# Modulation rows: eight products in the setup and sixteen in the mixer's first steps, and score rounds that alternate row halves and banks

## The chip, the cores and the metric

The kernel runs on one core of a Trainium2 chip. The metric is the device time of one execution in microseconds. TensorE is PE in the profile, VectorE DVE, ScalarE ACT, GpSimd POOL, and SyncE, which issues most DMAs, SP.

## What is computed

One layer of a streaming encoder trunk over a sample of 64 rows and a prompt of 2048 rows, width D = 1024. Each of the two sequences has its own conditioning vector `c`, from which six modulation rows are made:

```python
mod = jax.nn.silu(c) @ w_ada + b_ada                     # w_ada: 1024 x 6144, 24 MB
sh1, sc1, g1, sh2, sc2, g2 = jnp.split(mod, 6, -1)
h = x * (1 + sc1) + sh1
proj = h @ w_in                                          # 1024 x 1792: q, k, v, a, g
attn = window_attention(q, k, v, bias, sinks)            # 8 heads of 64, 2 key heads, window 128
conv = silu(layer_norm(depthwise_conv31(a * sigmoid(g)))) # 512 channels
mix = concat([attn, conv]) @ w_out                       # 1024 x 1024
x = layer_norm(ALPHA * x + (1 + g1) * mix, ln1_g, ln1_b)
h2 = x * (1 + sc2) + sh2
ff = hierarchical_moe(h2)                                # 16 experts, 2 per row
x = layer_norm(ALPHA * x + (1 + g2) * ff, ln2_g, ln2_b)
```

All is float32. The outputs are the new rows, the last keys and values and the last inputs of the convolution.

## The kernel before

It has five stages, one after the other: `setup`, `mix`, `route`, `experts` and `finish`. A barrier of all engines ends the setup. The change touches the first two.

**Setup.** `w_ada` is read in 12 chunks (`ADA_CHUNKS`) of 512 columns, 2 MB each, into a ring of three buffers. For each chunk TensorE multiplies with `c_silu` as the stationary operand (128 rows by the 2 sequences) in 8 steps of the contraction (L419); a float32 product runs as two passes, so 16 passes a chunk. VectorE copies the 2 x 512 result (L451), TensorE transposes it (L410), and at the end VectorE adds `b_ada`, makes the rows that the later stages want (L455 to L468), and TensorE and ScalarE bring them into rows, which SP stores in DRAM as `vec_rows` (L306). Beside this ScalarE and VectorE split w_in (8 pieces of 128x1792) and w_out (8 pieces of 128x1024) into a high and a low float16 part, `hi` by ScalarE (L370) and `lo` by VectorE (L445), through a ring of three buffers `raw_weights`. ScalarE starts on the pieces when it has the bias table of the attention, which goes once through DRAM (L366). The engines run in order, so VectorE's copies of the chunks and its pieces stand in one fixed order.

**Mixer.** 17 tiles of 128 rows, tile 0 being the sample's 64 rows. It is a software pipeline written out by hand: in step i, tile i is projected (lag 0), tile i-1 has its attention and its convolution (lag 1, `j1`), tile i-2 its output product (`j2`), tile i-3 its layer norm and router logits (`j3`). Steps 0 to 3 are unrolled, steps 4 to 15 are a loop over two steps, and the rest is unrolled again. Each engine has a `step(i)` with its work in a fixed order, and semaphores between them. TensorE's order in a step: transpose of `y`, score rounds 0 and 1, projection q, transpose of `y_tok` (the "z" turn), projection kv, score rounds 2 and 3, transposes of q and k, projections g and a, transposes of h2 and router product, the four p transposes with their products with v, transposes of `gate` and of the next tile's `x_h`, output product, transpose of `o_tok`. VectorE's order: taps 0 to 9 of the convolution (4 instructions a tap, L964 and L969), statistics of `y`, score rounds 0 and 1 (L985), taps, statistics of the norm, taps, rounds 2 and 3, taps, the gate (L1059), taps, and the low part of the next tile's transposed input, `hT_lo` (L1078).

A score round r takes two heads of the same key head `s = r // 2`: it contracts over the 64 rows `s*HD:(s+1)*HD` of `qT` and `kT`, and both heads' results lie in one PSUM bank:

```python
s = r // 2
for e in range(2):
    g = (2 * r + e) % GROUP
    mm = pe.matmul(score[r % 2][:n, e, lo:hi], qT[s * HD:(s + 1) * HD, p, g, :n],
                   M["kT"][s * HD:(s + 1) * HD, p, lo:hi], start=True, stop=True)
```

The mixer's SP queue begins with the load of tile 0's `x_h` and of the five `rows` out of `vec_rows`; POOL then modulates `x_h` (L718 and L720), and TensorE transposes it (L1089, names `turn<-ident,x_h`).

## Time and profile before

| | us |
|---|---|
| time, median of 3 runs | 1636.15 (1628.01 to 1651.61) |
| the profiled execution | 1632.99 |
| its span | 1631.2 |
| TensorE busy | 1398.7 (86%) |
| VectorE busy | 1300.8 (80%) |
| ScalarE busy | 795.6 (49%) |
| GpSimd busy | 533.2 (33%) |

The span runs from the first to the last instruction of the program. Setup and mixer lie between 0 and about 905 us, the routing and the experts behind them. TensorE's 86% is a mean over stages: the mixer's slices are all at nine tenths or more.

### The profile page before, as it was taken

The page shows a single profiled execution, that of the slowest core. Times are in us where ns is not written, and L with a number is a line of the kernel's source. Part 1 is how long each engine was busy: PE and PEld are TensorE (multiplying, and loading weights), DVE is VectorE, ACT ScalarE, POOL GpSimd, SP SyncE. Part 2 cuts the span into 40 slices and gives each one's busy share as a digit, 9 for nine tenths or more (in the row PEclk, how much of TensorE's full clock was granted, in tenths as well). Part 3 has the DMA queues.
Part 4 walks back from the last instruction along what each step waited for, and adds up shares of the span by engine and source line. Part 5 has one row for each costly group of instructions (what it writes and reads, how often), then busy time and mean ns, then how long its engine had stood idle before and what let it go on. Part 6 is the DMA issues. An engine that isn't in the chain of part 4 may idle for free. (4 is left out here: it accounts for less than half of the span.)

```text
span 1631.2 us, 25759 instructions
## 1 busy us (share of the span) xinstructions
PE 1398.7 (86%) x7082; PEld 774.3 (47%) x7082; DVE 1300.8 (80%) x3336; ACT 795.6 (49%) x1443; POOL 533.2 (33%) x388
## 2 busy tenths in 40 slices
PE   5987899999999999999997643899999999997565
PEld 1113555666656666666665322444444454443221
DVE  0521999989989898989999126899989999995588
ACT  0411344444344434444443200788888888885122
POOL 0002024455544344445544430122222222220653
PEclk9998899999999999999997665899999999998798
DMA  9955002111110111111111128557996322232897
GB/s 323 399 218 170 16 1 79 53 53 52 52 51 28 39 52 39 52 52 52 39 43 41 39 87 287 185 201 266 333 346 256 117 104 103 104 114 99 233 331 245
DMA packets 90720, 218.28 MB, mean 134 GB/s; under 512 B 8034, under 2 KB 42758, under 8 KB 88591
## 3 DMA queue, kind: packets, MB, share of 16 engines
q1 hardware_dynamic: 65554, 136.25, 23.3%
q0 software_dynamic: 11808, 43.00, 8.8%
q10 hardware_dynamic: 13277, 38.20, 6.0%
q14 instruction: 61, 0.50, 0.1%
q8 instruction: 20, 0.33, 0.1%
HBM read 165.90 MB, written 51.56 MB: 133 GB/s over the span
## 5 line engine op out<-in xcount | busy, mean ns | idle before, releaser
L969 DVE SCALAR_TENSOR_TENSOR y_sum<-uT,w_dw_cols,y_sum 128x128 f32<-128x128 f32 (+1 forms) x1972 | 511.2, 344 | 0.0
L1690 DVE SCALAR_TENSOR_TENSOR w_gate_up_lo<-w_gate_up_ring,w_gate_up_hi 128x2048 f16<-128x2048 f16 x96 | 219.4, 2287 | 35.0 <-ACT w_gate_up_hi L1612 35.0
L1612 ACT ACTIVATE w_gate_up_hi<-w_gate_up_ring 128x2048 f16 x96 | 182.8, 1907 | 60.4 <-SPq L1570 39.5
L1096 PE MATMUL bank<-w_in_hi,hT_hi 128*128 128x512 f16 (+3 forms) x544 | 193.9, 356 | 1.1 <-DVE hT_lo L1078 1.1
L1096 PE MATMUL bank<-w_in_lo,hT_hi 128*128 128x512 f16 (+3 forms) x544 | 193.6, 356 | 0.0
L1096 PE MATMUL bank<-w_in_hi,hT_lo 128*128 128x512 f16 (+3 forms) x544 | 193.2, 355 | 0.0
L1593 POOL COPY slot_index<-slot_token 128x1 int32 (+1 forms) x48 | 57.0, 1188 | 350.1 <-PE eturn L1754 307.5
L1733 PE MATMUL ps_up<-w_gate_up_hi,slot_rowsT_hi 128*128 128x512 f16 x384 | 147.2, 383 | 21.8 <-DVE slot_rowsT_lo L1715 21.8
L1733 PE MATMUL ps_up<-w_gate_up_lo,slot_rowsT_hi 128*128 128x512 f16 x384 | 146.8, 382 | 0.0
L1733 PE MATMUL ps_up<-w_gate_up_hi,slot_rowsT_lo 128*128 128x512 f16 x384 | 146.7, 382 | 0.0
L727 POOL TENSOR_TENSOR y_small<-y_small,mhalf 128x1 f32<-128x1 f32 (+1 forms) x17 | 9.3, 549 | 364.3 <-DVE y_small L1000 364.3
L1721 DVE SCALAR_TENSOR_TENSOR w_down_lo<-w_down_ring,w_down_hi 128x2048 f16<-128x2048 f16 x48 | 109.7, 2286 | 7.4 <-ACT w_down_hi L1666 7.4
L1096 PE MATMUL bank<-w_out_hi,mixT_hi 128*128 128x512 f16 (+1 forms) x272 | 104.9, 386 | 0.4 <-DVE logits L1064 0.4
L1096 PE MATMUL bank<-w_out_lo,mixT_hi 128*128 128x512 f16 (+1 forms) x272 | 104.7, 385 | 0.0
L1096 PE MATMUL bank<-w_out_hi,mixT_lo 128*128 128x512 f16 (+1 forms) x272 | 104.6, 384 | 0.0
L903 ACT COPY pT<-turn 128x512 f32<-128x512 f32 x60 | 33.8, 587 | 127.1 <-PE turn L1089 127.1
L419 PE MATMUL ps_mod<-w_ada_ring,c_silu 128*2 128x512 f32 x192 | 87.4, 610 | 8.3 <-DVE c_silu L434 4.3
L1666 ACT ACTIVATE w_down_hi<-w_down_ring 128x2048 f16 x48 | 91.8, 1911 | 4.9 <-issue 1.7
L1949 PE MATMUL ps_v<-expert_pick,ident 128*128 128x512 f32 (+1 forms) x68 | 42.3, 707 | 42.2 <-DVE expert_pick L1900 42.2
L1096 PEld LDWEIGHTS bank<-w_in_hi,hT_hi 128*128 128x128 f16 (+1 forms) x544 | 53.9, 99 | 51.6 <-ACT v L803 4.1
L940 ACT CAST mixT_hi<-turn 128x512 f16<-128x512 f32 (+1 forms) x17 | 9.7, 573 | 140.6 <-PE turn L1089 140.6
L1096 PEld LDWEIGHTS bank<-w_in_hi,hT_lo 128*128 128x128 f16 (+1 forms) x544 | 54.0, 99 | 50.4 <-issue 1.8
(256 smaller groups left out, 2935.9 us busy)
## 6 DMA issues: line engine op xcount, KB each, us to landing
w_ada_ring<-in_w_ada SPq DMA_DIRECT2D x12, 2048.0 KB, 14.7
expert_rows<-out_rows ACTq DMA_DIRECT2D x48, 512.0 KB, 2.7
w_gate_up_ring<-in_w_gate SPq DMA_DIRECT2D x16, 1024.0 KB, 8.7
w_gate_up_ring<-in_w_up SPq DMA_DIRECT2D x16, 1024.0 KB, 12.0
w_down_ring<-in_w_down SPq DMA_DIRECT2D x16, 1024.0 KB, 12.9
x_h<-in_x_prompt SPq DMA_DIRECT2D x16, 512.0 KB
x_res<-in_x_prompt SPq DMA_DIRECT2D x16, 512.0 KB, 3.3
hidden<-h SPq DMA_DIRECT2D x16, 512.0 KB, 2.6
```

The costliest lines, as they stand in the source:

```text
L419: mm = pe.matmul(ps_mod[c % 2][:], c_silu[:, k:16:KD], w_ada[:, c % ADA_RING, k, :], start=(k == 0), stop=(k == KD - 1))
L903: last = act.copy(pT[:, f % 2].rearrange("p h k q -> p (h k) q"), w[:, :, :])
L940: act.copy(mixT[0][:, 0:4, :n], turn_bank("o", 0)[:, :, :n]).then_inc(oT_hi_ready, 1)
L969: dve.scalar_tensor_tensor(total, u, w, y_sum[:, c, :n], ALU.mult, ALU.add).then_inc(taps_done, 1)
L1096: mm = pe.matmul(out, x[xp][:, k, :n], w[wp][:, k, cols], start=(k == 0 and wp == xp), stop=(k == KD - 1 and xp == 1))
L1593: pool.tensor_copy(index[:, c:c + 1], K["slot_token"][:, tile_at(j)]).then_inc(index_ready, 1)
L1612: act.activation(gate_up_parts[0][:, at, k:k + KD // 2, :, :].rearrange("p k a n -> p (k a n)"), w_gate_up[:, bass.ds(b, 1), k:k + KD // 2 ...
L1666: act.activation(down_parts[0][:, c, :, :].rearrange("p k n -> p (k n)"), w_down[:, bass.ds(b, 1), :, :].rearrange("p b k n -> p (b k n)") ...
L1690: dve.scalar_tensor_tensor(flat[1], w_gate_up[:, bass.ds(b, 1), k, :, :].rearrange("p b k a n -> p (b k a n)"), W_SCALE, flat[0], ALU.mult ...
L1721: dve.scalar_tensor_tensor(flat[1], w_down[:, bass.ds(b, 1), :, :].rearrange("p b k n -> p (b k n)"), W_SCALE, flat[0], ALU.mult, ALU.subt ...
L1733: mm = pe.matmul(out, x, w, start=(k == 0 and xp == wp), stop=(k == blocks - 1 and xp == 1))
L1949: pe.matmul(ps_v[b][h][:n, :], ident[:n, :n], picked[:n, pb, cols], start=False, stop=True).then_inc(added, 1)
```

## The change

Five things:

1. The setup makes two of the six modulation rows, shift and scale of the first norm, by eight products of 256 columns. The stationary operand is now `c_tiled`, 128 columns wide: the sample's vector 64 times and the prompt's 64 times, so that a product's result lies broadcast over the partitions, and VectorE adds it to the broadcast `b_ada` in `rows` in one instruction. The transposes are gone. POOL modulates tile 0 in the setup.
2. The other four rows are made by sixteen products in the mixer, in eight slots of two: in step 0 slots 0 and 1, in step 1 slots 2 to 4, in step 2 slots 5 to 7. A slot stands in one of three places of the step: "scores" (after projection kv), "router" (before the p transposes) and "turned" (after the transposes of `x_h`). The products write the score banks; VectorE has to empty them before the next score rounds.
3. Their chunks of `w_ada`, 1 MB each, go through two buffers, in memory (`late`) that later holds `v1`, `n1`, `h2` and `h2T`; `c_tiled` lies in `x_res`.
4. The prompt's rows and the last row for the final stage are stored to `vec_rows` from inside the mixer.
5. A score round r takes head r of both key heads. Its two products contract over different 64 rows and write different banks. Rounds 0 and 1 are waited for together, as are 2 and 3.

```diff
-ADA_CHUNKS = 12
-ADA_COLS = 6 * D // ADA_CHUNKS
+ADA_COLS = 256
+ADA_QUARTERS = D // ADA_COLS
+ADA_FIRST = 2 * ADA_QUARTERS
+ADA_LATER = [(v, q) for v in (2, 3, 4, 5) for q in range(ADA_QUARTERS)]
+ADA_SLOTS = {"scores": {0: 0, 1: 2, 2: 5}, "router": {1: 3, 2: 6}, "turned": {0: 1, 1: 4, 2: 7}}
...
+                dve.wait_ge(b_rows_loaded, 32)
+                for h in range(ADA_FIRST):
+                    v, q = divmod(h, ADA_QUARTERS)
+                    dve.wait_ge(ada_done, h + 1)
+                    part = M["rows"][:, 1 - v, q * ADA_COLS:(q + 1) * ADA_COLS]
+                    dve.scalar_tensor_tensor(part, ps_mod[h % 2][:, 0:ADA_COLS], 1.0 * v, part, ALU.add, ALU.add).then_inc(mod_ready, 1)
+                    rest(h)
+                for i in range(ADA_FIRST, len(pieces)):
+                    rest(i)
...
+                    if is_tile(i, 0):
+                        for h in range(2, 6):
+                            load_ada(h)
+                    if is_tile(i, 1):
+                        sp.wait_ge(gate_row_ready, 1)
+                        sp.dma_start(vec_rows[2, 0:1, :], rows[SMP:SMP + 1, 2, :]).then_inc(mod_stored, 16)
+                        for h in range(6, 12):
+                            load_ada(h)
+                        load_last(0)
...
+                def use_ada(h):
+
+                    v, q = ADA_LATER[h]
+                    cols, acc = slice(q * ADA_COLS, (q + 1) * ADA_COLS), score[h % 2][:, 0, :]
+                    dve.wait_ge(ada_done, h + 1)
...
+                    elif v == 4:
+                        dve.scalar_tensor_tensor(rows[:, 3, cols], acc, 1.0, rows[:, 3, cols], ALU.add, ALU.add).then_inc(shifted, 1)
+                        dve.wait_ge(shifted, 3 * q + 1)
+                        dve.tensor_tensor(acc, rows[:, 3, cols], ln1_rows[:, 1, cols], ALU.mult).then_inc(shifted, 1)
+                        dve.wait_ge(shifted, 3 * q + 2)
+                        dve.wait_ge(ada_used, h - ADA_QUARTERS + 1)
+                        dve.tensor_tensor(rows[:, 3, cols], rows[:, 3, cols], ln1_rows[:, 0, cols], ALU.mult).then_inc(shifted, 1)
+                        dve.tensor_tensor(rows[:, 4, cols], acc, rows[:, 4, cols], ALU.add).then_inc(ada_used, 1)
...
-                    if r >= 2 or not is_tile(j, 0):
-                        pe.wait_ge(scores_used, count(4, j, r - 1))
-                    s = r // 2
-                    for e in range(2):
-                        g = (2 * r + e) % GROUP
-                        mm = pe.matmul(score[r % 2][:n, e, lo:hi], qT[s * HD:(s + 1) * HD, p, g, :n],
+                    if r == 2 or r == 0 and not is_tile(j, 0):
+                        pe.wait_ge(scores_used, count(4, j, r))
+                    for s in range(KV):
+                        mm = pe.matmul(score[s][:n, r % 2, lo:hi], qT[s * HD:(s + 1) * HD, p, r, :n],
                                        M["kT"][s * HD:(s + 1) * HD, p, lo:hi], start=True, stop=True)
                     mm.then_inc(scores_done, 1)
+
+                def ada_product(h):
+
+                    pe.wait_ge(ada_loaded[h % 2], 16 * (h // 2 + 1))
+                    if h >= 2:
+                        pe.wait_ge(ada_used, h - 1)
+                    for k in range(KD):
+                        mm = pe.matmul(score[h % 2][:, 0, :], c_tiled[:, k, :], w_ada[h % 2][:, k, :], start=(k == 0), stop=(k == KD - 1))
+                    mm.then_inc(ada_done, 1)
+
+                def ada_slot(i, place):
+                    if not (isinstance(i[0], int) and i[1] in ADA_SLOTS[place]):
+                        return
+                    if (j := lagged(i, 1)) is not None:
+                        pe.wait_ge(scores_used, count(4, j, 2 if place == "scores" else 4))
+                    for h in range(2):
+                        ada_product(2 * ADA_SLOTS[place][i[1]] + h)
+
+                def ada_emptied(i, place):
+
+                    if isinstance(i[0], int) and i[1] in ADA_SLOTS[place]:
+                        pe.wait_ge(ada_used, 2 * ADA_SLOTS[place][i[1]] + 2)
```

What stands in a row, first for TensorE in the mixer, at the turn from step 0 to step 1. Before (`turn` and `score` are PSUM tiles, the number is the bank; `x2` are the two heads of a round):

```order
L1089 MATMUL turn0<-ident,gate 128x64 x4
L1089 MATMUL turn1<-ident,x_h 128x128 x4
L1089 MATMUL turn0<-ident,x_h 128x128 x4
L1117 MATMUL score0<-kT,qT 64x192 x2
L1117 MATMUL score1<-kT,qT 64x192 x2
```

After:

```order
L1180 MATMUL turn0<-ident,gate 128x64 x4
L1180 MATMUL turn1<-ident,x_h 128x128 x4
L1180 MATMUL turn0<-ident,x_h 128x128 x4
L1216 MATMUL score0<-late,x_res 128x256 x8
L1216 MATMUL score1<-late,x_res 128x256 x8
L1206 MATMUL score0<-kT,qT 64x192
L1206 MATMUL score1<-kT,qT 64x192
L1206 MATMUL score0<-kT,qT 64x192
L1206 MATMUL score1<-kT,qT 64x192
```

Slot 1, two products of 8 matmuls, stands between the transposes of tile 1 and the first score round, and the score rounds alternate between the banks with every head.

VectorE at the end of step 1 and the start of step 2. Before:

```order
L1059 SCALAR_TENSOR_TENSOR gate<-gate,bank 128x512
L969 SCALAR_TENSOR_TENSOR y_sum<-uT,w_dw_cols,y_sum 128x64 x16
L969 SCALAR_TENSOR_TENSOR y<-uT,w_dw_cols,y_sum 128x64 x4
L1078 TENSOR_TENSOR hT_lo<-turn,hT_hi 128x512 x2
L964 TENSOR_SCALAR y_sum<-uT,w_dw_cols,cols 128x128 x4
```

After:

```order
L1149 SCALAR_TENSOR_TENSOR gate<-gate,bank 128x512
L1019 SCALAR_TENSOR_TENSOR y_sum<-uT,w_dw_cols,y_sum 128x64 x16
L1019 SCALAR_TENSOR_TENSOR y<-uT,w_dw_cols,y_sum 128x64 x4
L1168 TENSOR_TENSOR hT_lo<-turn,hT_hi 128x512 x2
L1037 SCALAR_TENSOR_TENSOR rows<-score,rows 128x256
L1039 TENSOR_TENSOR score<-rows,ln_rows 128x256
L1042 TENSOR_TENSOR rows<-rows,ln_rows 128x256
L1043 TENSOR_TENSOR rows<-score,rows 128x256
L1037 SCALAR_TENSOR_TENSOR rows<-score,rows 128x256
L1039 TENSOR_TENSOR score<-rows,ln_rows 128x256
L1042 TENSOR_TENSOR rows<-rows,ln_rows 128x256
L1043 TENSOR_TENSOR rows<-score,rows 128x256
```

The use of slot 4 has come between `hT_lo` and the first tap of tile 1.

## Rows read from the trace of the kernel before

**Rows 1.** The page's first line.
```profile
span 1631.2 us, 25759 instructions
```
**Rows 2.** Page, costliest groups (busy us, mean ns); PE's timeline: start us, us.
```profile
L419 PE MATMUL ps_mod<-w_ada_ring,c_silu 128*2 128x512 f32 x192 | 87.4, 610 | 8.3 <-DVE c_silu L434 4.3
...
36.15 7.03 PE L419 MATMUL ps_mod<-w_ada_ring,c_silu 128*2 128x512 f32 x16
```
**Rows 3.** Timeline, from the setup's end to the mixer's first products.
```profile
120.97 0.57 SPq L651 DMA_DIRECT2D x_h<-in_x_sample  x1
...
127.32 2.33 POOL L718 TENSOR_TENSOR x_h<-x_h,rows 64x1024 f32<-64x1024 f32 x1 [83.89 <-DMA rows<-vec_rows]
...
132.11 1.11 PE L1089 MATMUL turn<-ident,x_h 64*128 64x64 f32 x8 [14.44 <-POOL x_h L720]
134.15 0.64 PE L1096 MATMUL bank<-w_in_hi,hT_hi 128*64 128x512 f16 x1 [0.92 <-DVE hT_lo L1078]
```
**Rows 4.** Timeline of ACT and DVE in the setup; last a DMA row (KB, us to landing).
```profile
42.12 3.28 ACT L370 ACTIVATE w_in_hi<-raw_weights 128x1792 f16<-128x1792 f32 x2
45.96 0.34 ACTq L342 DMA_DIRECT2D raw_weights<-in_w_in  x1
...
53.91 1.70 ACT L370 ACTIVATE w_in_hi<-raw_weights 128x1792 f16<-128x1792 f32 x1 [5.87 <-DMA raw_weights<-in_w_in]
...
55.64 2.03 DVE L445 SCALAR_TENSOR_TENSOR w_in_lo<-raw_weights,w_in_hi 128x1792 f16<-128x1792 f32 x1 [2.51 <-ACT w_in_hi L370]
...
71.89 1.06 ACT L370 ACTIVATE w_out_hi<-raw_weights 128x1024 f16<-128x1024 f32 x1 [1.62 <-DMA raw_weights<-in_w_out]
...
101.23 1.22 DVE L445 SCALAR_TENSOR_TENSOR w_out_lo<-raw_weights,w_out_hi 128x1024 f16<-128x1024 f32 x1 [0.27 <-ACT w_out_hi L370]
...
x_res<-in_x_prompt SPq DMA_DIRECT2D x16, 512.0 KB, 3.3
```
**Rows 5.** PE's timeline: the `x_h` transposes of tiles 1, 2, 3, 4 and 16.
```profile
156.26 1.20 PE L1089 MATMUL turn<-ident,x_h 128*128 128x128 f32 x8
...
187.27 1.71 PE L1089 MATMUL turn<-ident,x_h 128*128 128x128 f32 x7
...
222.93 0.60 PE L1089 MATMUL turn<-ident,x_h 128*128 128x128 f32 x4
...
268.42 0.60 PE L1089 MATMUL turn<-ident,x_h 128*128 128x128 f32 x4
...
812.55 0.60 PE L1089 MATMUL turn<-ident,x_h 128*128 128x128 f32 x4
```
**Rows 6.** Windows: two steps of the loop, and steps 0 to 2.
```profile
core 0: us, PE busy (x) PEld busy (x) DVE busy (x) ACT busy (x) POOL busy (x), PEclk, DMA share, GB/s
448.73:539.66 90.93, 88.67 (x524) 55.85 (x523) 84.79 (x313) 39.08 (x106) 42.31 (x26) 1.00 0.13 47
...
132.11:222.93 90.82, 83.61 (x456) 49.09 (x457) 63.74 (x280) 26.46 (x89) 15.26 (x8) 0.91 0.15 54
```
**Rows 7.** Timeline in the loop, PE then DVE.
```profile
416.78 1.99 PE L1117 MATMUL score<-kT,qT 64*128 64x256 f32 x8
...
486.85 0.38 PE L1096 MATMUL bank<-w_in_hi,hT_lo 128*128 128x512 f16 x1
487.06 1.19 PE L1173 MATMUL bank<-w_router,h2T 128*128 128x20 f32 x10
...
450.06 1.52 DVE L1078 TENSOR_TENSOR hT_lo<-turn,hT_hi 128x512 f16<-128x512 f32 x2 [1.30 <-ACT hT_hi L922]
454.15 1.36 DVE L964 TENSOR_SCALAR y_sum<-uT,w_dw_cols,cols 128x128 f32<-128x128 f32 x4 [2.57 <-issue]
...
496.37 1.53 DVE L1078 TENSOR_TENSOR hT_lo<-turn,hT_hi 128x512 f16<-128x512 f32 x2 [0.34 <-ACT hT_hi L922]
```
**Rows 8.** Timeline in step 2, PE then DVE.
```profile
203.76 0.46 PE L1089 MATMUL turn<-ident,y_tok 64*128 64x64 f32 x4 [1.75 <-ACT y_tok L811]
...
202.82 0.41 DVE L1011 TENSOR_TENSOR mixT_lo<-turn,mixT_hi 128x256 f16<-128x256 f32 x1
...
217.62 4.17 DVE L969 SCALAR_TENSOR_TENSOR y_sum<-uT,w_dw_cols,y_sum 128x128 f32<-128x128 f32 x16
```

259 lines of the change are left out of this document (154 added, 105 removed).

## The prediction

> **What bounds the kernel now.** I read the page's span first [rows 1], then the groups and the timeline of TensorE in the setup [rows 2], the hand-over from setup to mixer [rows 3], the conversion of the weights [rows 4], the starts of the mixer's steps [rows 5], and last, inside a step, TensorE against VectorE [rows 6 to 8].
>
> The setup is a TensorE stage. Its twelve modulation products hold 87.4 us of passes, and each chunk is 16 passes in 7.03 us [rows 2]. Then come the store of `vec_rows`, a barrier, and the mixer's loads; POOL gets its rows only at 127.32 and TensorE turns the first tile at 132.11 [rows 3]. ScalarE and VectorE convert 16 weight pieces beside it and are done at 102.5 [rows 4].
>
> The mixer's steps, from one `x_h` transpose to the next, take 24.15, 31.0, 35.66 and 45.49 us [rows 5], then 12 steps take 544.1 us, 45.3 each. In two of those steps TensorE is busy for 88.67 of 90.93 us and VectorE for 84.79 [rows 6]: TensorE sets the pace, with VectorE 3 us a step behind it.
>
> **Part 1, the setup.** It keeps 8 products of 256 columns instead of 12 of 512. A pass of 512 float32 columns costs 7.03/16 = 0.44 us [rows 2], so one of 256 costs 0.215 and a product of 16 passes 3.44 us. The stationary operand is now 128 columns wide. The router's passes load such weights and finish one every 1.19/10 = 0.12 us (their last one's tail included), which is below 0.215: the load stays hidden, and I take 3.44. TensorE's setup work falls from 87 to 28 us, so it no longer decides. The conversion does. It starts when the bias table is in: at 42.12 now [rows 4]. VectorE waits for the small loads before it builds `c_tiled`, so product 0 starts later than today's, some 21 to 26, but is 3.6 us shorter, and the table's two DMAs meet a less busy queue. I put the start at 38 (36 to 43).
>
> A piece of w_in costs ScalarE 1.70 and VectorE 2.03 us, one of w_out 1.06 and 1.22 [rows 4]. The load of piece i+2 goes out when piece i-1 is split: 45.96 now, landing at 53.91, 8 us later, behind 2 MB modulation chunks. A 512 KB load with the queue to itself lands in 3.3 us [rows 4], so 896 KB takes some 4.4. With three buffers a w_in piece then comes every (4.4 + 1.7 + 2.03 + 0.3)/3 = 2.8 us. VectorE puts one product's add between two pieces, and TensorE can be only two products ahead, 3.5 us each, some at the low clock after the wait for piece 0. So I take 3.3 a piece: 38 + 8 x 3.3 = 64. The eight of w_out come every (3.3 + 1.06 + 1.22 + 0.3)/3 = 2.0 us: 80. The row store and POOL's modulation of tile 0 (2 x 2.33 us [rows 3]) run beside them. The barrier costs about a microsecond, and `x_h` is ready, so the 11.1 us from the first mixer DMA at 120.97 to the transpose at 132.11 [rows 3] shrink to nothing. **First transpose at 81 (74 to 90) instead of 132.11: a gain of 51 us.** If the cover goes (the table no earlier than 43, contended loads), 42 us.
>
> **Part 2, the sixteen late products.** They are 8 slots of two, 2 x 3.44 = 6.9 us each, 55 us in all, on the engine that sets the pace. Over steps 0 to 2 TensorE is busy for 83.61 of 90.82 us today [rows 6], so up to 7 us could be absorbed. But VectorE decides there:
>
> - Step 0 (slot 0): VectorE is idle. +7.2.
> - Step 1 (slots 1, 2, 3): slot 2 waits till rounds 0 and 1 are read, and rounds 2 and 3 till slot 2 is added, about 2.3 us of new waits, against today's short ones. +21.6.
> - Step 2 (slots 4, 5, 6): today from the `x_h` transpose at 187.27 to the `y_tok` transpose at 203.76 it is VectorE's 40 taps that are waited for [rows 5, 8], and TensorE waits for 1.75 [rows 8]. After: VectorE must first add slot 4, whose two products take four operations each (0.41 us for 128x256 [rows 8], so some 2 us for the last product), and starts its taps 6.9 + 0.7 later. Nothing is absorbed: TensorE stands about 7 us before `y_tok` (some 1.7 of it paid again at the low clock). Slot 5 ends in another wait of 2.3 for its four operations. Slot 6 is added ahead of 16 taps (4.17 us [rows 8]) and the gate, where TensorE has some 3.5 us of other work: 2.5. Together +28.8.
> - Step 3 (slot 7, before the output product): both engines shift alike. +6.9.
>
> **Sum: 64 us (55 to 70).** SP's queue gets 16 loads of 1 MB, two buffers deep. The load for a slot is issued at the end of the one before it, at least 9 us ahead, and 1 MB lands in about 5, so I cost them at nothing; the first tile-1 load is now behind 6.3 MB of others and lands some 25 us into the mixer, POOL adds 4.7, and TensorE asks at 31. If that cover is gone, 1 to 4 us.
>
> **Part 3, the score rounds.** A group of two rounds is four float32 products of 64 rows, 8 passes in 1.95 us (1.99 with the tail [rows 7]), two groups a step. Before, all four stand in one row half; after, halves and banks alternate. No row of this trace has two halves side by side. Bounds: no overlap, 0; or down to the rate of weight loads, 8 x 0.12 = 0.96, a saving of 1.0 a group. In between: a head's two passes follow each other, the first pass of the other half can stand beside the second, which leaves 5 of 8 passes: 0.65 a group, 1.3 a step. I take that, since nothing in the rows limits it further.
>
> The Trainium skill (TensorEngine Tiling, Key Properties and Gotcha 1) says that tiles run in parallel if they write different PSUM banks, which is what the change arranges; up to 2x. No row here shows it. By it the group would fall to 1.0 us.
>
> But VectorE caps what this is worth. Over two steps it waits 1.30 and 0.34 us at `hT_lo` for what TensorE's `x_h` transposes start; the 2.57 us at the loop's edge are its own [rows 7]. Take the first two away and 90.93 becomes 89.3: **0.8 us a step, 11 us over 13 steps** (0 if nothing overlaps, 14 if VectorE's small waits shrink as well). Both rounds of a pair are now waited for before the first is read. That is 1 us later at worst, and the overlap gives most of it back: nothing.
>
> **Sum:** 1631.2 - 51 + 64 - 11 = 1633 us span. The profiled execution took 1632.99, 1.8 more than its span [rows 1], so about **1635 us**, beside 1633 of the profiled and 1636 of the median of the runs. About 2% (33 us) is what a measurement of this kernel can tell from no change.
>
> **Rivals.**
>
> 1. No overlap of the halves: part 3 is 0. For it: it isn't in the trace, and float32 passes may hold the whole array. 1635 + 11 = 1646.
> 2. The start goes better: the table at 34, pieces at the unhindered 2.8 us, first transpose at 72, and VectorE's waits in step 2 half as long (VectorE reaches slot 5 early). 1635 - 9 - 7 = 1619. With slots partly absorbed as well (up to the 7 us above, and 5 more of passes at the low clock that today's waits cause), 1607.
> 3. **Slower, by one mechanism:** the late products run at TensorE's low level. The granted clock over steps 0 to 2 is 0.91, against 1.00 later [rows 6]. The first tile's projection, after TensorE stood 14.44 us, has passes of 0.64 us, against 0.38 in the steady steps [rows 3, 7]: the 0.21 us of 512 columns at 2.4 GHz doubled to 0.43 at 1.2. Slots 2, 5 and 6 come near waits. If all sixteen ran so, a product costs 6.9, +55: 1690. It passes 2% from 5.5 us a product on. Against: around each slot TensorE has 7 us and more of other work, and in the steady steps waits of 1 us leave the clock at 1.00.
> 4. Weight loads not hidden. The Trainium skill (TensorE: Matmul & The Clock Gate, Part 3) says that a weight load overlaps a running matmul only if its row group differs; a late product uses all rows throughout. The score passes, all in one half, stand 0.24 us apart although each has its own load [rows 7], so the trace speaks against it. As a mechanism of this kernel, a pass would be 0.215 + 0.12, a product 5.4 us: 16 x 1.9 = +31 in the mixer, 1666, still within 2%.
>
> **Chances.** Forecast, within 14 us of 1635: 0.50. No overlap: 0.15. Better start: 0.17. Rival 3: 0.04, rival 4: 0.05. The rest, 0.09, is split between more waits (1660) and more absorbed (1600). Range 1608 to 1660: it holds the forecast, rivals 1 and most of 2, and leaves about 0.2 out. Faster by over 2%: 0.09; within 2%: 0.84; slower by over 2%: 0.07.
>
> **What would show it.** In the profile after: the first `x_h` transpose at about 81; products at 3.4 to 3.6 us; `x_h` transposes 31, 53, 64 and 52 us apart; a wait of some 7 us before `y_tok` in step 2; score groups at 1.3 us instead of 1.95; `hT_lo` without a wait for ScalarE and 44.5 us a step with TensorE now the one that idles. The prediction is wrong if the setup ends beyond 90 (conversion bound by something else than its loads), if a slot takes over 9 us, or if VectorE's step shrinks too.

## The result, and the profile after

The changed kernel takes 1667.57 us (median of 4 runs, 1665.39 to 1670.97) beside 1636.35 for the kernel before in the same call: a ratio of 1.0195, 95% interval 1.015 to 1.0239. It is about 2% slower, and the forecast of 1635, with its range up to 1660, was wrong. One of the four executions of unroll_score (below) took 1871.46 us at a mean granted clock of 0.749 and is left out of its median and ratio (with it the median is the 1613.6 that a later expectation quotes); no other run stands apart like this. The profiled execution took 1669.02 us with a span of 1667.3, 36.1 more than before [rows 1].

The first thing to read is where the span went. The starts of the mixer's steps cut it into four stretches; each figure is the difference of two starts of `x_h` transposes, the last runs to the span's end:

```
                  first x_h   x_h 0 to 4   x_h 4 to 16   rest     span
before              132.11      136.31       544.13     818.68   1631.2
after                98.58      198.28       553.35     817.05   1667.3
difference          -33.5       +62.0         +9.2       -1.6     +36.1
forecast            -51         +63          -10          0       +2
```

So the late products cost what was forecast, and two other terms failed, by about 18 us each: the start, and the loop. The rows behind the table, PE's timeline after, `x_h` transposes of tiles 0, 1, 2, 3, 4 and 16 (start us, us; to be held against [rows 3, 5]):

```profile
98.58 1.10 PE L1180 MATMUL turn<-ident,x_h 64*128 64x64 f32 x8 [23.18 <-PEq L473]
...
129.87 1.20 PE L1180 MATMUL turn<-ident,x_h 128*128 128x128 f32 x8
...
182.17 2.01 PE L1180 MATMUL turn<-ident,x_h 128*128 128x128 f32 x8
...
246.06 2.00 PE L1180 MATMUL turn<-ident,x_h 128*128 128x128 f32 x8
...
296.87 0.60 PE L1180 MATMUL turn<-ident,x_h 128*128 128x128 f32 x4
...
850.22 0.60 PE L1180 MATMUL turn<-ident,x_h 128*128 128x128 f32 x4
```

**The setup after** (answers to [rows 4]). ScalarE's timeline first, then VectorE's, PE's and POOL's. In brackets stands how long the engine had been idle and what ended it:

```profile
33.14 0.45 ACTq L391 DMA_DIRECT2D flipped_bias<-bias_rows  x1
41.29 1.90 ACT L393 COPY bias<-flipped_bias 128x2048 f32<-128x2048 f32 x1 [11.22 <-DMA flipped_bias<-bias_rows]
43.09 3.28 ACT L397 ACTIVATE w_in_hi<-raw_weights 128x1792 f16<-128x1792 f32 x2
...
69.29 1.06 ACT L397 ACTIVATE w_out_hi<-raw_weights 128x1024 f16<-128x1024 f32 x1 [0.69 <-DMA raw_weights<-in_w_out]
...
78.26 1.06 ACT L397 ACTIVATE w_out_hi<-raw_weights 128x1024 f16<-128x1024 f32 x1 [7.92 <-DVE w_in_lo L459]
```
```profile
54.10 0.42 DVE L466 SCALAR_TENSOR_TENSOR rows<-ps_mod,rows 128x256 f32<-128x256 f32 x1 [2.72 <-PE ps_mod L436]
...
75.44 0.42 DVE L466 SCALAR_TENSOR_TENSOR rows<-ps_mod,rows 128x256 f32<-128x256 f32 x1 [8.52 <-PE ps_mod L436]
75.78 2.02 DVE L459 SCALAR_TENSOR_TENSOR w_in_lo<-raw_weights,w_in_hi 128x1792 f16<-128x1792 f32 x1
77.71 3.36 DVE L459 SCALAR_TENSOR_TENSOR w_out_lo<-raw_weights,w_out_hi 128x1024 f16<-128x1024 f32 x1
...
81.00 3.36 DVE L459 SCALAR_TENSOR_TENSOR w_out_lo<-raw_weights,w_out_hi 128x1024 f16<-128x1024 f32 x1
...
84.28 1.22 DVE L459 SCALAR_TENSOR_TENSOR w_out_lo<-raw_weights,w_out_hi 128x1024 f16<-128x1024 f32 x1
...
96.24 1.23 DVE L459 SCALAR_TENSOR_TENSOR w_out_lo<-raw_weights,w_out_hi 128x1024 f16<-128x1024 f32 x1 [1.76 <-ACT w_out_hi L397]
```
```profile
33.05 3.62 PE L436 MATMUL ps_mod<-w_ada_more,x_res 128*128 128x256 f32 x16
47.32 10.19 PE L436 MATMUL ps_mod<-late,x_res 128*128 128x256 f32 x32 [10.65 <-DVE rows L466]
...
69.48 5.92 PE L436 MATMUL ps_mod<-late,x_res 128*128 128x256 f32 x16 [5.06 <-DMA late<-in_w_ada]
```
```profile
76.04 3.95 POOL L349 TENSOR_TENSOR x_h<-x_h,rows 64x1024 f32<-64x1024 f32 x1 [31.64 <-DVE rows L466]
80.07 3.20 POOL L351 TENSOR_TENSOR x_h<-x_h,rows 64x1024 f32<-64x1024 f32 x1
```

Buffers share memory, so that the names mislead: `late<-in_w_ada` is a chunk of `w_ada`, and `x_res` here is `c_tiled`. What there is to see: ScalarE stands 11.22 us for the flipped bias table while its first three weight pieces lie ready; VectorE stands 8.52 us for the eighth product, with the low part of a ready piece behind it; ScalarE stands 7.92 us for that low part. And while POOL modulates tile 0 (3.95 and 3.20 us, where it took 2.33 each in the kernel before [rows 3]), VectorE's first two low parts of w_out take 3.36 us each instead of 1.22. The whole conversion ends at 96.24 + 1.23 = 97.5, and the first transpose follows at 98.58.

**Steps 0 to 3.** PE's timeline in step 2, then a window over the four steps:

```profile
207.40 0.69 PE L1180 MATMUL turn<-ident,y_tok 64*128 64x64 f32 x4 [7.27 <-ACT y_tok L861]
...
211.84 7.07 PE L1216 MATMUL score<-late,x_res 128*128 128x256 f32 x32
...
220.69 0.72 PE L1206 MATMUL score<-kT,qT 64*128 64x128 f32 x8 [1.78 <-DVE rows L1043]
```
```profile
core 0: us, PE busy (x) PEld busy (x) DVE busy (x) ACT busy (x) POOL busy (x), PEclk, DMA share, GB/s
98.58:296.86 198.28, 180.37 (x972) 122.93 (x973) 122.82 (x480) 45.40 (x142) 36.42 (x21) 0.94 0.42 135
```

A slot of two products is 32 passes in 7.07 us, 0.22 a pass, its weight loads hidden; the wait before `y_tok` is 7.27; the granted clock is 0.94, not a half.

**The loop.** PE's timeline in one step that begins behind the loop's edge (6, 8, 10 and so on; the even steps below), then VectorE's at that edge. `turn<-ident,late` are the transposes of h2, and `late` at L853 is `v`: they share their memory (answers to [rows 7]):

```profile
489.71 1.13 PE L1206 MATMUL score<-kT,qT 64*128 64x256 f32 x8
491.59 0.39 PE L1187 MATMUL bank<-w_in_hi,hT_hi 128*128 128x512 f16 x1 [0.75 <-ACT late L853]
...
497.78 0.66 PE L1180 MATMUL turn<-ident,y_tok 128*128 128x128 f32 x4 [0.83 <-ACT y_tok L861]
...
510.01 1.19 PE L1180 MATMUL turn<-ident,late 128*128 128x128 f32 x8 [2.02 <-POOL late L804]
511.00 0.63 PE L1187 MATMUL bank<-w_in_hi,hT_hi 128*128 128x512 f16 x1
...
513.98 0.54 PE L1187 MATMUL bank<-w_in_lo,hT_hi 128*128 128x512 f16 x1
514.36 0.38 PE L1187 MATMUL bank<-w_in_hi,hT_lo 128*128 128x512 f16 x1
```
```profile
482.47 1.35 DVE L1014 TENSOR_SCALAR y_sum<-uT,w_dw_cols,cols 128x128 f32<-128x128 f32 x4 [2.58 <-issue]
484.43 1.91 DVE L1019 SCALAR_TENSOR_TENSOR y_sum<-uT,w_dw_cols,y_sum 128x128 f32<-128x128 f32 x7 [0.60 <-DVE y_sum L1014]
```

A score group takes 1.13 us instead of 1.99 [rows 7]. The intervals between `x_h` transposes alternate: 43.76 us (before 44.62), and mostly 48.75 to 49.04 where an even step begins (one 47.16; before 46.31 to 46.41). So a step without the edge became 0.86 us shorter and one with it 2.4 longer. The rows name what is late: TensorE waits 0.83 us for `y_tok`, which it does not in the kernel before, and 2.02 us for POOL's h2, and after the second wait the passes start 0.43 us apart (the low of the two levels, 1.2 GHz) for eight passes before they return to 0.215 (2.4 GHz). One interval of the twelve is 52.71.

The interval of 47.16 us is worth a second look. Its waits are nearly the same (0.94 and 2.02 us), but the passes behind h2 start 0.22 us apart at once:

```profile
695.40 1.09 PE L1180 MATMUL turn<-ident,late 128*128 128x128 f32 x8 [2.02 <-POOL late L804]
696.33 0.38 PE L1187 MATMUL bank<-w_in_hi,hT_hi 128*128 128x512 f16 x1
```

So the same wait is followed by the low clock in four of this trace's five even intervals and not in the fifth, and with the clock up the step is 1.6 us shorter.

### The profile page after: what moved, and what is told of

Same layout as the page of the kernel before. It is cut to its first block and busy times, and to the rows that moved or that the text cites. A ratio compares the mean times of both kernels' runs of the same rounds, so it can differ in the third digit from the quotient of the medians.

```text
span 1667.3 us, 26062 instructions
## 1 busy us (share of the span) xinstructions
PE 1386.2 (83%) x7225; PEld 816.7 (49%) x7225; DVE 1314.7 (79%) x3356; ACT 796.6 (48%) x1442; POOL 535.6 (32%) x388
## 5 line engine op out<-in xcount | busy, mean ns | idle before, releaser
L1187 PEld LDWEIGHTS bank<-w_in_lo,hT_hi 128*128 128x128 f16 (+1 forms) x544 | 54.6, 100 | 46.3 <-issue 3.2
```

The costliest lines, as they stand in the source:

```text
L1187: mm = pe.matmul(out, x[xp][:, k, :n], w[wp][:, k, cols], start=(k == 0 and wp == xp), stop=(k == KD - 1 and xp == 1))
```

## The experiments

Each label is one kernel. The ratios are to the kernel before, in the same call. The intervals are read off as above; for the even ones the median stands (with late products, the new rounds and the loop's edge some are about 47.2 and others about 48.9):

```
                     median us  ratio (95%)             first x_h  0 to 4   4 to 16  odd/even interval
before                1636.35   -                         132.11   136.31   544.13   44.62 / 46.4
after                 1667.57   1.0195 (1.015-1.0239)      98.58   198.28   553.35   43.76 / 48.9
score_alone           1640.60   1.0025 (1.0005-1.0044)    134.37   138.14   551.98   43.77 / 48.3
late_alone            1671.37   1.0205 (1.0163-1.0248)     99.66   205.19   548.48   44.62 / 47.1
score_mid             1620.82   0.9887 (0.9846-0.9928)    134.71   136.67   531.78   43.76 / 44.3
short_late            1631.07   0.9971 (0.9946-0.9997)     99.00   165.41   551.84   43.77 / 48.7
ahead                 1660.67   1.0115 (1.0059-1.017)      91.55   202.08   550.39   43.77 / 47.4
after_mid             1648.13   1.0053 (1.0026-1.008)      99.48   198.27   531.24   43.77 / 44.9
score_fill            1629.34   0.9954 (0.9925-0.9983)    133.88   138.19   549.21   43.77 / 46.5
unroll_score          1609.45   0.9837 (0.9766-0.9909)    134.85   137.94   525.36   43.77 / 43.77
unroll_after          1633.30   0.9979 (0.9963-0.9996)    100.58   200.39   525.20   43.77 / 43.77
unroll_before         1620.98   0.9907 (0.9878-0.9936)    135.41   138.34   535.48   44.62 / 44.62
bias_late             1662.39   1.0174 (1.0135-1.0212)     89.86   200.32   547.66   43.77 / 48.8
ahead_bias            1666.23   1.0225 (1.015-1.0301)      96.61   198.26   552.10   43.76 / 48.9
short_setup           1659.87   1.0149 (1.0103-1.0195)     91.39   199.88   547.23   43.76 / 48.8
bias_ahead1           1656.56   1.0109 (1.0069-1.0149)     91.81   201.79   547.83   43.77 / 48.9
bias_unroll           1628.40   0.9934 (0.9911-0.9957)     92.84   200.12   529.71   43.77 / 43.77
unroll_score_again    1614.57   0.9845 (0.9812-0.9879)    135.97   139.99   529.76   43.77 / 43.77
```

### The parts apart, and the loop's loss

**score_alone**, the kernel before with the new score rounds only:

```diff
...
-                    for e in range(2):
-                        g = (2 * r + e) % GROUP
-                        mm = pe.matmul(score[r % 2][:n, e, lo:hi], qT[s * HD:(s + 1) * HD, p, g, :n],
+                    for s in range(KV):
+                        mm = pe.matmul(score[s][:n, r % 2, lo:hi], qT[s * HD:(s + 1) * HD, p, r, :n],
...
```

The rest of the edit gives VectorE, ScalarE and the products with `v` the new order of heads and the wait in pairs.

> The kernel before with the score rounds of the change alone (halves and banks alternate, rounds waited for in pairs); setup and modulation untouched. Theory A (the score rounds themselves lengthen the loop: the score group is shorter, TensorE comes earlier to the h2 transposes, waits 2 us there instead of 1.13, and its granted clock falls afterwards): odd steps 43.8 us, steps with the loop's edge 48.8 instead of 46.3, 1636 + 9 = 1645 us. Rival B (the loop lost time through something else of the change, such as the late products' phase or the shared memory): both kinds of step gain 0.86 us or stay, 1626 to 1630 us.

**late_alone**, the changed kernel with the old rounds (the same edit the other way round), so the new setup and the late products together:

> The changed kernel with the old score rounds. Theory A: the loop's steps are those of before, 44.6 and 46.3 us, first x_h transpose at 98, x_h transpose of tile 4 some 198 us later; 1667 - 9 = 1658 us. Rival B: steps with the loop's edge still take 48 us or more, 1667 us or above.

**score_mid**, score_alone with the transposes of h2 in the middle of projection a:

```diff
...
+    product(PB["a"][:rows_of(j0), 0:CH], hT, M["w_in"], rows_of(j0), slice(A0, A0 + CH),
+            (lambda k: turn_h2() if k == 3 and j3 is not None else None)).then_inc(proj_done, 1)
...
```

> As the run with the score rounds alone, but the h2 transposes stand in the middle of TensorE's projection a (after 4 of its 8 contraction steps) instead of ahead of it, so that 2.6 us of its own work lie where it waited 2.0 us. Theory A: no wait there, no low clock, the steps with the edge fall to 44.5 to 45.5 us, odd ones stay at 43.8: 1636 - 11 = 1625 us. Rival C (VectorE and its loop edge set the step, whatever TensorE does): the steps with the edge stay at 47 us or more, 1640 us or more.

The rounds alone change nothing (+0.25%), though each group got 0.86 us quicker: steps 4 to 16 take 7.9 us more, 3.7 of them in one long interval (52.01). The intervals are those of theory A, and the time is 4 us under its 1645. Setup and late products together hold the whole loss: with the old rounds the time is 1671.4, 13 us above theory A's 1658. Its loop is nearly that of before, as A has it, but steps 0 to 3 take 205.19 us and not 198, and each even step 0.8 us more than before. And moving one wait turns the rounds' nothing into -1.1%: 12.3 us fewer in steps 4 to 16 than the kernel before, of which the rounds' 0.86 a step are 10. Some of the rest may be the 1.13 us wait that the kernel before has at the same place; no run has the move with the old rounds, so how much of the gain is the move's alone stays open. PE's timeline of score_alone, at the even step's h2; then the window of two steps of score_mid ([rows 6] is the same of before):

```profile
475.86 1.14 PE L1115 MATMUL score<-kT,qT 64*128 64x256 f32 x8
...
484.86 1.39 PE L1089 MATMUL turn<-ident,h 128*128 128x128 f32 x8 [2.00 <-POOL h L756]
```
```profile
450.00:537.70 87.70, 84.97 (x523) 52.98 (x521) 84.27 (x313) 39.11 (x107) 42.37 (x26) 1.00 0.13 48
```

The window's clock is 1.00, and the two steps in it take 87.9 us from `x_h` transpose to `x_h` transpose instead of 90.9.

**after_mid**, the same move in the changed kernel:

> The changed kernel with the transposes of h2 in the middle of projection a (after its contraction step 3) instead of ahead of it. In the changed kernel the steps that hold the loop's edge wait 2.02 us for POOL there, and projection a then takes 6.8 us instead of 5.2. Theory A (that wait and the low clock behind it are what the quicker score rounds brought on, as the same edit on the kernel before with the new rounds showed with -20): edge steps 44 to 45 us instead of 48.8, first transpose of tile 4 to that of tile 16 532 to 536 us instead of 553, time 1646 to 1651. Rival B (in the changed kernel the 0.6 us gap of VectorE behind the loop's edge and the table's code hold the edge too): edge steps 46 or more, time 1656 or more.

1648.13 and even intervals of 44.83 to 45.20: theory A, 19 us recovered. They stay 0.6 us above score_mid's 44.3. The 0.60 us gap of VectorE (the last row quoted of the changed kernel's loop), which before and score_alone do not have and late_alone has, is the size of that, and so is TensorE's wait for `y_tok` (0.85 to 1.22 us here, 0.3 at most in score_mid); late_alone's even intervals are 0.8 above those of before as well. Why VectorE has this gap was not found.

**score_fill**, score_alone with work in place of the wait: a price of the clock without a change to the order.

```diff
+                        if isinstance(i[0], int) is False and i[1] == 0:
+                            pe.wait_ge(q_ready, count(1, j0, 1))
+                            for k in range(8):
+                                pe.matmul(PB["a"][:P, 0:CH], hT[0][:, k, :P], M["w_in"][0][:, k, A0:A0 + CH], start=True, stop=True)
                         pe.wait_ge(h2_ready, count(2, j3, 2))
```

> The kernel before with the new score rounds, and in the six steps of the loop that hold its edge eight more passes of 128x512 ahead of the wait for h2, into the bank that projection a restarts (1.7 us of work that fills the wait of 2 us). Nothing is left out. Theory A (the wait costs twice: itself, and through the granted clock of 0.89 behind it): with TensorE busy in place of waiting, the edge steps fall from 48.2 to about 46.6 us although work was added, and projection a takes 5.2 us; time some 9 us under the 1640.6 without the passes. Rival B (the low clock comes from elsewhere, as from the load on the whole chip): edge steps stay at 48.2 or grow to 49, time 1640 to 1646.

Four of the even intervals are 46.3 to 47.05 us instead of 48.0 to 48.3, with 1.7 us of passes *added*, and the time falls from 1640.6 to 1629.3, as theory A has it. A window over one such interval, from `x_h` transpose to `x_h` transpose, in which the wait for h2 is 0.28 us and the passes behind it stand 0.22 us apart:

```profile
546.21:592.53 46.32, 44.63 (x272) 27.18 (x271) 42.30 (x157) 19.57 (x53) 21.16 (x13) 1.00 0.13 46
```

So of the wait's price about 1.8 us a step is the clock behind it and not the wait, in agreement with the 1.6 us between the two kinds of even interval above. Two of the profile's twelve intervals were long (50.41 and 47.68), so the stretch of twelve steps hides this; the single intervals and the 10 runs show it.

**unroll_score, unroll_before, unroll_after**: the mixer's loop written out.

```diff
 def over_steps(eng, body, first=0, tiles=TILES):
-    last = tiles // 2 * 2
-    for i in range(first, LOOP_FROM):
-        body((0, i))
-    with eng.Fori(LOOP_FROM // 2, last // 2) as m:
-        body((m, 0))
-        body((m, 1))
-    for i in range(last, tiles + 3):
+    for i in range(first, tiles + 3):
         body((0, i))
```

The edit does more than its name says: the experts' stage goes through the same helper (`over_steps(eng, body, tiles=SLOT_TILES)`), so its loop is written out too. What it does to the mixer is therefore read from the mixer's own intervals, and not from the time.

> The kernel before with the new score rounds, the mixer's loop written out in full. The steps that hold the loop's edge took 48.0 to 48.3 us and the others 43.8; VectorE stands 2.6 us at the first tap behind the edge. Theory A (VectorE's start behind the edge delays the gate and the norm, and so h2, in every second step): without the edge all steps take 43.8 to 44.5, first transpose of tile 4 to that of tile 16 about 530 us instead of 552, time about 1620. Rival B (the extra time belongs to the even step's own buffers): 48 us in every second step also without the loop, time 1640. Rival C (longer straight code costs at each fetch): 2 us and more a step on both kinds, time 1650 or more.

> The kernel before, old score rounds, with the mixer's loop written out in full. It separates the gain of the new rounds from that of the missing edge. Theory A: all steps take 44.6, the time of its odd steps; first transpose of tile 4 to that of tile 16 535 us instead of 544, time about 1626, and so the new rounds are worth 0.86 us a step (10 us in 12 steps) where the edge does not take them back. Rival B (the wait of 1.13 us for h2 has no part in the edge): even steps stay at 46.3, time 1636.

> The changed kernel with the mixer's loop written out in full. Without the loop the kernel before with the new score rounds took 43.8 us in every step. Theory A (the edge, and nothing in the late products, is what the changed kernel's steps 4 to 15 lose): the same 43.8 here, first transpose of tile 4 to that of tile 16 about 526 us instead of 553, and with start and first steps as before, 98.6 and 198, the time about 1640. Rival B (something that the late rows left behind, such as the rows that VectorE reads, holds the steps also without the loop): steps over 44.5 and time over 1648.

The steps of all three are as theory A had them: with the edge gone every step is 43.77 us with the new rounds and 44.62 with the old, so the rounds are worth 0.85 a step, 10 us in twelve steps: just what the forecast said, in a kernel without the edge. The times are 5 to 11 us under theory A's (1620, 1626 and 1640). Most of that fits the experts' loop: from tile 16's `x_h` transpose to the span's end the written-out kernels take 806.3 to 810.3 us and before, score_alone and after 816.5 to 818.7. So of the 34.8 us between the spans of after and unroll_after 28 are in steps 4 to 16 and 11 in the rest; start and first steps give back 4. VectorE at the same place of unroll_score (the taps of a new tile) has no gap:

```profile
450.18 0.69 DVE L1072 TENSOR_TENSOR hT_lo<-turn,hT_hi 128x512 f16<-128x512 f32 x1 [0.16 <-ACT hT_hi L916]
450.78 1.34 DVE L958 TENSOR_SCALAR y_sum<-uT,w_dw_cols,cols 128x128 f32<-128x128 f32 x4
```

The Trainium skill (Runtime: NRT & Kernel Launch, Instruction fetch mechanics) says that a taken branch whose target is out of the fetched pages stalls the engine while they are fetched. The trace agrees: 2.58 us of "issue" behind the branch, none without it. That it is the fetch, and not another cost of the branch, no run here tells.

**unroll_score_again**, the same kernel as unroll_score once more:

> The kernel before with the new score rounds and the mixer's loop written out, once more in five rounds, since its first interval was wide (0.977 to 0.991). It is the fastest kernel of the study. Theory A (it is the quicker rounds' gain that the loop's edge took back): 1609 to 1618, at least 7 us under the kernel before with the old rounds and no loop (1621.0). Rival B (its first runs were lucky): 1619 or more.

0.9845 (0.9812 to 0.9879), 1.5% below the kernel before, and without the late products; no other kernel of the study is faster. Some 8 us of its gain are in the experts' stage and not in the mixer. 1614.6 lies in theory A's range, but only 6.4 under unroll_before's 1621.0 and not 7; its profile has one long interval.

### The late products

**short_late**, the sixteen late products cut to an eighth (it leaves out most of four modulation rows):

```diff
-                    for k in range(KD):
-                        mm = pe.matmul(score[h % 2][:, 0, :], c_tiled[:, k, :], w_ada[h % 2][:, k, :], start=(k == 0), stop=(k == KD - 1))
+                    mm = pe.matmul(score[h % 2][:, 0, :], c_tiled[:, 0, :], w_ada[h % 2][:, 0, :], start=True, stop=True)
```

> The changed kernel with each of the sixteen late products cut to one of its eight contraction steps (the four later modulation rows are not what they should be); loads, adds, stores and waits stay. It takes 16 x 14 x 0.215 = 48 us of passes off TensorE. Theory D (late products cost their own passes, on the engine that sets the pace): 1667 - 45 = 1622 us. Rival E (VectorE's adds and taps behind them set the pace, and passes hide under them): only some 25 us less, 1642 us.

Between the theories: 1631.1, 36 us less, where D had 45 and E 25. Seven eighths of 55 us, 48, left TensorE; steps 0 to 3 became only 32.9 us shorter, because waits and a lower clock took the place of passes. They are still 29 us longer than before; 7 of these are the passes left, and the other 22 or so are the waits around the slots and the clock behind them, which no run takes apart. The window of steps 0 to 3 has TensorE busy for 143.58 of 165.41 us at a granted clock of 0.86:

```profile
99.00:264.41 165.41, 143.58 (x748) 84.36 (x749) 121.95 (x480) 45.46 (x142) 36.45 (x21) 0.86 0.49 162
```

### The start

**ahead**, VectorE adds the products of three more chunks before it takes up a piece:

```diff
-                    rest(h)
-                for i in range(ADA_FIRST, len(pieces)):
+                    if h >= 3:
+                        rest(h - 3)
+                for i in range(ADA_FIRST - 3, len(pieces)):
```

> The changed kernel, in whose setup VectorE subtracts and adds for a bias product only after three more products have been given to TensorE: in the changed kernel's trace VectorE stands 2.72, 1.09, 1.10, 1.10 and 8.52 us for products of the setup (14.5 us in sum), with the low parts of weight pieces queued behind. Theory A (these turns between TensorE and VectorE are what the forecast of the start left out): first x_h transpose 12 to 14 us earlier, at 85 to 87 instead of 98.6, time about 1654. Rival B (ScalarE's copies and the weight loads set the pace, at 2.8 us per piece of w_out): the start stays within 3 us, at 96 to 99, and the time at 1665 to 1668.

Neither: 91.55, 7.0 us earlier, half of what was expected. The expectation's wording has the edit the wrong way about: VectorE's adds run ahead of its pieces, and so let TensorE run ahead.

**bias_late**, the table's copy behind three pieces:

```diff
-                act.wait_ge(bias_loaded, 16)
-                act.copy(M["bias"][:], flipped[:, :, ::-1]).then_inc(bias_turned, 1)
                 for i, (_, (hi, _), cols) in enumerate(pieces):
+                    if i == 3:
+                        act.wait_ge(bias_loaded, 16)
+                        act.copy(M["bias"][:], flipped[:, :, ::-1]).then_inc(bias_turned, 1)
```

> The changed kernel with ScalarE's copy of the flipped bias table put behind its first three weight pieces. In the changed kernel ScalarE stands 11.22 us for that table's load and copies it at 41.29; the three pieces were issued at 10.5 to 13.3 and landed within 15.4 us, so by 29. Theory A (the wait for the table is the step of the forecast that moved the start of the conversion from 38 to 43): conversion starts at 32, the later loads start up to 8 us sooner, first x_h transpose 5 to 9 us earlier, at 90 to 94, time 1659 to 1663. Rival B (VectorE's wait for the last bias product, whose 1 MB load lands at 69.4, decides): the start stays at 98 to 99 or comes later, since earlier pieces take the DMA's time from that load; time 1667 or a little more.

89.86 and 1662.39, so theory A. ScalarE now converts while the table is under way:

```profile
34.41 3.28 ACT L397 ACTIVATE w_in_hi<-raw_weights 128x1792 f16<-128x1792 f32 x2 [3.70 <-DMA bias_rows<-bias_row]
38.64 1.70 ACT L397 ACTIVATE w_in_hi<-raw_weights 128x1792 f16<-128x1792 f32 x1 [0.95 <-DVE w_in_lo L459]
43.61 1.90 ACT L395 COPY bias<-flipped_bias 128x2048 f32<-128x2048 f32 x1 [3.27 <-DMA flipped_bias<-bias_rows]
```

The median fell by only 5.2 of the 8.7; its four runs spread over 10 us. The start itself is not the same in every profile of one setup: 98.58 to 100.58 in the five profiles of the changed one (after, late_alone, after_mid, short_late, unroll_after), 89.86 here and 92.84 in bias_unroll. So differences of less than 3 us between two starts say nothing.

**ahead_bias**, both edits:

> Both edits of the setup together: the bias table's copy behind three weight pieces, and VectorE's adds three products ahead of the split pieces (alone: first x_h transpose at 91.6, time 1660.7). Theory A (the two are separate causes and add up): first x_h transpose at 83 to 87, time 1652 to 1656. Rival B (with VectorE's turns gone the weight loads of a ring of three, 4.6 us from issue to landing, set the pace, whenever it starts): 89 to 92, time 1658 to 1661.

A miss for both theories: 96.61, worse than either alone. VectorE's timeline shows why:

```profile
65.96 0.42 DVE L466 SCALAR_TENSOR_TENSOR rows<-ps_mod,rows 128x256 f32<-128x256 f32 x1 [7.78 <-PE ps_mod L436]
66.30 12.12 DVE L459 SCALAR_TENSOR_TENSOR w_in_lo<-raw_weights,w_in_hi 128x1792 f16<-128x1792 f32 x4
```

The pieces now come early and the `w_ada` chunks late. Three adds stand ahead of each piece, so VectorE waits 7.78 us for a product with pieces ready behind it, then has four in a row, and for that time ScalarE has no free buffer and no load goes out. The four take 12.12 us where 2.02 each would be 8.1; POOL modulates tile 0 in that stretch (66.56 to 74.61).

**bias_ahead1**, as ahead_bias but one product ahead:

> The changed kernel, the bias table's copy behind three weight pieces, and VectorE's adds one product ahead of the split pieces (not three). The table alone brought the first x_h transpose from 98.6 to 89.9; three products ahead alone to 91.6; both 96.6, since VectorE then stood for late products with ready pieces behind it. Theory A (what counts is that VectorE's fixed order meets the arrivals; one ahead fits the pieces' earlier arrival better than three): 86 to 91, time 1650 to 1660. Rival B (any add put ahead of a piece hurts once the pieces come early): 92 to 97, time 1660 or more.

91.81 and 1656.6: a start at the border of the two ranges, not to be told from the table's edit alone, with a time in theory A's. What decides among the orders is not settled by it.

**short_setup**, the eight products of the setup cut to an eighth (it leaves out most of two modulation rows):

```diff
-                    for k in range(KD):
-                        mm = pe.matmul(ps_mod[h % 2][:, 0:ADA_COLS], c_tiled[:, k, :], w_ada[h % ADA_RING][:, k, :], start=(k == 0), stop=(k == KD - 1))
+                    pe.matmul(ps_mod[h % 2][:, 0:ADA_COLS], c_tiled[:, 0, :], w_ada[h % ADA_RING][:, 0, :], start=True, stop=True).then_inc(ada_done, 1)
```

> The changed kernel with each of the setup's eight products cut to its first of eight contraction steps (one of eight passes-pairs; the modulation rows of part 0 and 1 are therefore incomplete, everything else is done). It takes some 24 us of passes off TensorE in the setup and leaves all loads, copies and splits. Theory A (VectorE's turns with TensorE's products hold the pieces): first x_h transpose at 84 to 90 instead of 98.6. Rival B (the table, the loads with a ring of three and their landing set the start): 95 to 99.

91.39, a little outside theory A's range, and far from B's. TensorE's products and the turns that they impose are worth 7.2 us of the start. With them all but gone, ScalarE still waits for loads:

```profile
55.91 1.70 ACT L397 ACTIVATE w_in_hi<-raw_weights 128x1792 f16<-128x1792 f32 x1 [3.24 <-DMA raw_weights<-in_w_in]
...
77.88 1.06 ACT L397 ACTIVATE w_out_hi<-raw_weights 128x1024 f16<-128x1024 f32 x1 [2.23 <-DMA raw_weights<-in_w_out]
80.80 1.06 ACT L397 ACTIVATE w_out_hi<-raw_weights 128x1024 f16<-128x1024 f32 x1 [1.86 <-DMA raw_weights<-in_w_out]
```

A piece of w_out every 2.8 to 3.3 us (one after 1.5) is what a ring of three gives here, whose 512 KB loads took 3.8 us to land. The same view of the changed kernel's setup (20 to 98 us; KB each, median us to landing):

```profile
raw_weights<-in_w_in ACTq DMA_DIRECT2D x5, 896.0 KB, 5.5
...
raw_weights<-in_w_out ACTq DMA_DIRECT2D x8, 512.0 KB, 4.0
flipped_bias<-bias_rows ACTq DMA_DIRECT2D x1, 1024.0 KB, 8.1
```

**bias_unroll**, the two remedies that worked:

> The changed kernel with both remedies that worked: the mixer's loop written out in full (alone 1633.3) and the table's copy behind three pieces (first x_h transpose 8.7 us earlier alone). If start and loop are independent losses, as theory A has it: start at 89 to 91, steps of 43.8, time 1624 to 1627, still above the kernel before with the new rounds and no loop (1613.6), since the late products cost 62 us and the start returns 42. Rival B: the time saved at the start is eaten in the first steps, as in the run with products three ahead, whose steps 0 to 3 took 4 us longer: 1630 to 1634.

1628.4, 4.9 below unroll_after where theory A had 6 to 9: between the theories. The start came at 92.84 and not at 89 to 91, 7.7 before unroll_after's, and steps 0 to 3 took 200.1 us against its 200.4, so rival B's mechanism is out and the two losses add up, roughly. This fastest kernel with the late products is 14 us slower than unroll_score_again, which has neither them nor the new setup.

## Why the prediction was wrong, by its own steps

**Part 1, the start: forecast 81, measured 98.58. Wrong, the first failed step.** In its three terms:

- *Conversion starts at 38 (36 to 43)*: 43.09. The table's second DMA was issued at 33.14 and took 8.1 us. The text had its own price for this ("the table no earlier than 43") and did not take it. 5.1 us. This is the first part of the failed step.
- *A w_in piece every 3.3 us*: 43.09 to 69.29 for eight, 3.3. Right, though a load took 5.5 us and not the 4.4 of its sum.
- *A w_out piece every 2.0 us*: 69.29 to 97.5 for eight, 3.5 us each, 12.2 us more than forecast. Three things are in it. The eighth product came at 75.44, since its chunk landed late (TensorE's wait of 5.06) and its passes ran in 5.92 us instead of 3.62 at a granted clock of 0.63, and VectorE's fixed order held the last w_in piece behind it (ScalarE's wait of 7.92). Then VectorE's first two low parts of w_out took 3.36 us each instead of 1.22, 4.3 us in sum, while POOL modulated tile 0 (until 83.27), and the loads that waited for them went out late. The text had let that modulation "run beside them" at no cost; here both engines were slower side by side. No run takes POOL's work out, so the 4.3 us are read from the rows and not shown by an experiment. After that the pieces came every 2.7 to 3.0 (one after 1.7), because landing took 4.0 and not 3.3 us, and because ScalarE issues a load only behind its own copy: at 87.81 and 90.55, though VectorE was done with the two buffers at 87.15 and 90.05. The sum over three buffers had not counted that.

The runs price two shares: the table's place 8.7 us (5.7 by the start of bias_unroll), the products' turns 7.0 to 7.2, each to within the 2 or 3 us by which the start varies. They do not add (ahead_bias), so what the start would be with all of it right stays open; no kernel came below 89.9.

**Part 2, the late products: +64 (55 to 70). Right.** With the old rounds they cost 205.2 - 136.3 = 68.9 over steps 0 to 3, at the upper end of the range. The intervals forecast as 31, 53, 64, 52 came as 31.3, 52.3, 63.9, 50.8, the wait of some 7 us as 7.27, a pass as 0.22. Loads cost nothing. What the text did not expect is that in these steps the new rounds are worth 6.9 us (205.19 to 198.28), where they return waits that the slots brought in. Rival 3 (all late passes at the low level) and rival 4 (unhidden weight loads) are out by the same rows; this is how the measured 1667 agrees with rival 4's 1666 by accident only.

**Part 3, the rounds: forecast -10 in steps 4 to 16, measured +9.2. Wrong, the second failed step**, though its mechanism is right. The saving of a group is 0.86 and not 0.65; the first group's goes into projection q's wait of 0.8 us for ScalarE's copy of `v`, so that one group a step counts: 0.86. That is the 0.8 a step that the text had, for another reason: in it VectorE was the cap. What failed is the sentence on VectorE's 2.57 us at the loop's edge, "their own". It was left out of the sum because it does not depend on TensorE; but everything behind it does. VectorE's gate and norm, and so POOL's h2, are late by it in every second step. TensorE, now 0.86 us sooner there, waits 2.0 instead of 1.13, and behind 2.0 the granted clock mostly falls where behind 1.13 it never did. The new wait of 0.8 to 1.1 us for `y_tok` comes on top: the even interval grows by 0.9 + 0.8 + 1.7 (clock) - 0.86, some 2.5 us. score_fill shows the clock's share, score_mid that the wait's place decides, and the unrolled kernels that the edge is the origin. Not all of the 9.2 is the rounds'. late_alone, with the old rounds, already loses 4.3 us in these steps, by the wait for `y_tok`, for which the sum had no term; and some 4 us are one long interval (below).

The rival with the slower end named the right resource, the granted clock, in the wrong place.

## What to carry to other kernels

When an edit makes the leading engine quicker, list the waits that it already has later in the step and add the gain to each: a wait of 1.1 us that grew to 2.0 mostly cost twice its growth again in clock. Then move work of the same engine into that wait, or move the wait. In a stage where two engines serve two streams in one fixed order, a stream that comes earlier gains only if the order meets the arrivals of both; and a stall at a loop's edge belongs in the sum even if today's critical engine does not show it. Work that is moved beside another engine's is not free before the rows show it so. And before the time of an edited helper is read, look for all stages that call it.

## What the runs showed of the hardware

- Float32 score passes in alternate row halves and banks overlap: eight passes of 64 rows in 1.13 us with the tail instead of 1.99.
- The granted clock stays at 1.00 over waits of 0.8 and 1.13 us in the steady steps. Behind TensorE's wait of 2.0 us for h2 it fell in 26 of 40 cases, for some eight passes of 512 columns at 0.43 us, and stayed up in 14 (eight kernels with the new rounds and the loop's edge, five waits each: all five fell in score_alone, four in after, two in ahead). Behind the ten such waits of 1.13 to 1.16 us in before and late_alone it never fell. What decides at 2.0 us was not found.
- It also fell without a wait. In unroll_score_again, PE's windows of one long interval (47.69 us), in which no wait of TensorE but one of 0.83 is above 0.3 us:

```profile
606.00:618.00 12.00, 12.00 (x66) 6.25 (x63) 12.00 (x50) 7.88 (x24) 10.74 (x6) 1.00 0.16 64
618.00:630.14 12.14, 11.90 (x71) 11.55 (x69) 9.05 (x35) 2.24 (x4) 4.42 (x2) 0.66 0.22 69
```

  Intervals of this kind, about 4 us too long, stand once or twice in nine of the fifteen profiles with the new rounds, and in none of the three with the old. What sets them off was not found; three profiles are few to say that the old rounds never have them.
- The loop's branch left VectorE idle for 2.57 to 2.60 us at the next tile's first tap in the rows shown (2.9 at the longest), in before, after, score_alone and late_alone, and for nothing where the loop was written out.
- In the setup of the changed kernel VectorE's low part of a w_out piece took 3.36 us while POOL modulated tile 0 and 1.22 us behind it; POOL's two operations took 3.95 and 3.20 us beside VectorE and 2.33 each in the kernel before. Both slow ones end 1.1 us behind an end of POOL's (79.99 and 83.27), so the two engines seem to take turns there; no run tests it.
